# Moving fill matmuls, attention masks, state decay and output splits within the gated-delta stage of a two-layer streaming trunk

### What does this kernel compute?

```python
def step(s, inp):                       # gated delta rule, in chunks
    qc, kc, vc, gc, bc = inp
    gcum = jnp.cumsum(gc, axis=-1)
    diff = gcum[..., :, None] - gcum[..., None, :]
    decay = jnp.where(tril_incl, jnp.exp(jnp.where(tril_incl, diff, 0.0)), 0.0)
    kb = kc * bc[..., None]
    m = jnp.where(strict, jnp.einsum('bhid,bhjd->bhij', kb, kc) * decay, 0.0)
    rhs = jnp.concatenate([kb * jnp.exp(gcum)[..., None], vc * bc[..., None]], axis=-1)
    sol = lax.linalg.triangular_solve(eye + m, rhs, left_side=True, lower=True, unit_diagonal=True)
    w, u = sol[..., :dk], sol[..., dk:]
    v_new = u - jnp.einsum('bhid,bhdv->bhiv', w, s)
    att = jnp.einsum('bhid,bhjd->bhij', qc, kc) * decay
    o = (jnp.einsum('bhid,bhdv->bhiv', qc * jnp.exp(gcum)[..., None], s)
         + jnp.einsum('bhij,bhjv->bhiv', att, v_new))
    g_last = gcum[..., -1]
    k_end = kc * jnp.exp(g_last[..., None] - gcum)[..., None]
    s = jnp.exp(g_last)[..., None, None] * s + jnp.einsum('bhjd,bhjv->bhdv', k_end, v_new)
    return s, o
# o = (rms_norm(o, norm_g) * silu(z)) @ w_o
```

### What was edited?

It changes only where things stand in each engine's order in a GDN body, plus one copy cut into two:

- TensorE: the part between the `ks`/`qs` matmuls and the `tw` matmuls is taken out of the steps t = 2 and t = 3; one part more stands behind the last `o` matmuls and one more behind the state updates of the running streams. Two waits at t = 1 are dropped.
- ScalarE: `from_state` stands ahead of `new_values` at t = 0 too; the Silu of the next head's fourth convolution comes at t = 2, not t = 3.
- VectorE: the clearing of `d_s` and `attention(1)` move to the end of the doubling levels; the fourth convolution moves one step earlier; `decay_stream(0)` moves into t = 2; `outputs(t)` goes ahead of the state update; `new_stream(0)` goes behind the normalisation of `d_o`; the split of a gated output (`split_hidden`) now follows its own gate, so that the order is gate 0, split 0, gate 1, split 1.
- VectorE: the copy `c_P5` of level 5 covers two quarters of the partitions with one instruction each, not all with one.

```diff
--- before.py
+++ after.py
@@ -1003,7 +1003,7 @@
 
         LEVEL_PARTS = {1: (18, 19, 21), 2: (21, 22, 24), 3: (24, 25, 26), 4: (26, 27, 28), 5: (28, 29, 30),
                        6: (30, 31, 32)}
-        SEQ_PARTS = ((32, 33, 34, 35), (35, 35, 36, 37), (37, 38, 39, 40), (40, 41, 42, 42))
+        SEQ_PARTS = ((32, 33, 34, 35), (35, 35, 36, 37), (37, 37, 38, 39), (39, 39, 40, 40))
         QUADS = [slice(ROWS * q, ROWS * (q + 1)) for q in range(NROW)]
 
         def gdn_start(s_half):
@@ -1190,8 +1190,6 @@
                         pe.wait_ge(gdn["u"].sem, gdn["u"].at(s, after(LEVELS - 1, 1)))
                     else:
                         pe.wait_ge(gdn["state"].sem, gdn["state"].at(s, t - 1))
-                    if t == 1:
-                        pe.wait_ge(gdn["a"].sem, gdn["a"].at(s, 0))
                     both = d_s.rearrange("p v n -> p (v n)")
                     pe.matmul(ks, d_kq[:, 0, col(t)], both, start=True, stop=True)
                     pe.matmul(qs, d_kq[:, 1, col(t)], both, start=True, stop=True)\
@@ -1199,7 +1197,6 @@
                     if t == 1:
                         pe.wait_ge(d_sld.sem, d_sld.at(s))
                         pe.wait_ge(gdn["km"].sem, gdn["km"].at(s))
-                        pe.wait_ge(gdn["o"].sem, gdn["o"].at(s, t - 1))
                         for a in range(2):
                             for r in range(2):
                                 for j in range(NROW):
@@ -1231,13 +1228,13 @@
                 for v in range(2):
                     mm = pe.matmul(tw[:, col(v)], d_U[:, unit(v, PT), :], d_ws[:, v, :], start=True, stop=True)
                 mm.then_inc(gdn["tw_mm"].sem, gdn["tw_mm"].by)
-                parts(42, 43)
+                parts(40, 41)
                 pe.wait_ge(gdn["vn"].sem, gdn["vn"].at(s, PT))
                 pe.wait_ge(gdn["o"].sem, gdn["o"].at(s, PT - 1))
                 for v in range(2):
                     mm = pe.matmul(o[:, col(v)], d_at[:, unit(v, PT), :], d_vn[:, v, :], start=True, stop=True)
                 mm.then_inc(gdn["o_mm"].sem, gdn["o_mm"].by)
-                parts(43, 44)
+                parts(41, 43)
                 pe.wait_ge(gdn["ke"].sem, gdn["ke"].at(s, PT))
                 pe.wait_ge(gdn["state"].sem, gdn["state"].at(s, PT - 1))
 
@@ -1249,7 +1246,7 @@
                         mm = pe.matmul(msc[:, j, 2 * P * v:2 * P * (v + 1)], d_ke[two, v, :],
                                        d_vx[two, v, :, :].rearrange("p r n -> p (r n)"), start=True, stop=True)
                 mm.then_inc(gdn["ssu_mm"].sem, gdn["ssu_mm"].by)
-                parts(44, 48)
+                parts(43, 48)
                 pe.wait_ge(gdn["on"].sem, gdn["on"].at(s))
                 pe.wait_ge(gdn["s_new"].sem, gdn["s_new"].at(s, 1))
                 for v in range(2):
@@ -1399,16 +1396,13 @@
                     for v in range(2):
                         ins = act.activation(d_vn[:, v, :], msc[:, 2, col(v)], ACT.Copy, scale=num("beta", t, v))
                     ins.then_inc(gdn["vn"].sem, gdn["vn"].by)
+                act.wait_ge(gdn["att"].sem, gdn["att"].at(s, 1))
                 for t in range(PT):
-                    if t == 0:
-                        new_values(t)
-                        act.wait_ge(gdn["att"].sem, gdn["att"].at(s, 1))
-                        from_state(t)
-                    else:
-                        from_state(t)
-                        new_values(t)
+                    from_state(t)
+                    new_values(t)
+                    if t:
                         squares(t - 1)
-                    if t == 3:
+                    if t == 2:
                         conv_end(3)
                 from_state(PT)
                 new_values(PT)
@@ -1562,7 +1556,8 @@
                     if lv < SMALL:
                         ins = dve.tensor_tensor(c_P[:, v], bank5(v, 0), small_mask(lv), ALU.mult)
                     elif lv == SMALL:
-                        ins = dve.tensor_copy(c_P5[:, v], bank4(v, 0, slice(0, P)))
+                        for q in (QUADS[1], QUADS[3]):
+                            ins = dve.tensor_copy(c_P5[q, v], bank4(v, 0, q))
                     else:
                         q = slice(2 * ROWS, P)
                         ins = dve.tensor_copy(c_P6[q, v], bank4(v, 0, q, 0, 2 * ROWS))
@@ -1597,13 +1592,13 @@
                             d_km, d_kq[:, :, SEQ:TOK].unsqueeze(1).broadcast_to([P, 2, 2, P]),
                             cs[:, C_PCOL:C_PCOL + 2 * P].rearrange("p (r n) -> p r n", r=2).unsqueeze(2)
                               .broadcast_to([P, 2, 2, P]), ALU.mult).then_inc(gdn["km"].sem, gdn["km"].by)
-                    if lv == 3:
-                        dve.memset(d_s, 0.0).then_inc(gdn["s_zero"].sem, gdn["s_zero"].by)
-                        attention(0)
+                    if lv in (3, 6):
+                        attention(lv // 6)
                     if lv in (1, 2):
                         convolve(1, range(2 * lv - 2, 2 * lv))
                     if lv in (4, 5):
                         convolve(2, range(2 * lv - 8, 2 * lv - 6))
+                dve.memset(d_s, 0.0).then_inc(gdn["s_zero"].sem, gdn["s_zero"].by)
 
                 def key_ends(t):
                     dve.wait_ge(gdn["kt"].sem, gdn["kt"].at(s))
@@ -1655,15 +1650,19 @@
                     dve.scalar_tensor_tensor(out=d_og[v], in0=pair[v], scalar=nrm[:, 2:3], in1=d_z[v],
                                              op0=ALU.mult, op1=ALU.mult)\
                        .then_inc(gdn["og"].sem, gdn["og"].by)
+                    split_hidden(dve, d_og[v], i, v, s, gdn)
                 for t in range(PT):
                     key_ends(t)
                     less_old(t)
                     if t == 0:
-                        attention(1)
-                    if t in (1, 2):
-                        convolve(3, range(2 * t - 2, 2 * t))
+                        convolve(3, range(0, 2))
+                    if t == 1:
+                        convolve(3, range(2, CONV))
+                    if t == 2:
+                        decay_stream(0)
                     if t == 3:
                         less_old(PT)
+                    outputs(t)
                     dve.wait_ge(gdn["su_mm"].sem, gdn["su_mm"].at(s, t))
                     if t == 0:
                         dve.wait_ge(gdn["s_zero"].sem, gdn["s_zero"].at(s))
@@ -1674,26 +1673,22 @@
                                                        scalar=num("egl", t, v), in1=msc[:, 0, col(v)],
                                                        op0=ALU.mult, op1=ALU.add)
                     ins.then_inc(gdn["state"].sem, gdn["state"].by)
-                    outputs(t)
                 key_ends(PT)
-                decay_stream(0)
                 decay_stream(1)
                 dve.wait_ge(gdn["vn"].sem, gdn["vn"].at(s, PT))
                 spread_values()
                 outputs(PT)
                 dve.wait_ge(gdn["osq"].sem, gdn["osq"].at(s, NU - 1))
                 dve.tensor_scalar(d_os, d_os, 1.0 / P, RMS_EPS, ALU.mult, ALU.add).then_inc(gdn["oss"].sem, gdn["oss"].by)
-                new_stream(0)
                 dve.wait_ge(gdn["ostd"].sem, gdn["ostd"].at(s))
                 dve.reciprocal(d_ors, d_ors).then_inc(gdn["ors"].sem, gdn["ors"].by)
                 dve.wait_ge(gdn["ors"].sem, gdn["ors"].at(s))
                 flat_o = d_o.rearrange("p t v n -> p (t v) n")
                 dve.tensor_tensor(flat_o, flat_o, bc(d_ors, P), ALU.mult).then_inc(gdn["on"].sem, gdn["on"].by)
+                new_stream(0)
                 new_stream(1)
-                for v in range(2):
-                    gate_outputs(v)
-                for v in range(2):
-                    split_hidden(dve, d_og[v], i, v, s, gdn)
+                gate_outputs(0)
+                gate_outputs(1)
             for hf in range(2):
                 gdn_in_line(hf, body)
                 dve_down(dve, ("gdn", 0), proj_start(hf), ALPHA if hf == 0 else 1.0, stats=hf == 1)
```

### Where does the old version spend its time?

One profiled execution on the slowest core, in us unless ns is written; L12 is line 12 of the kernel. 1 busy time (PEld: TensorE's weight loads), 2 busy tenths in 40 slices (PEclk: granted clock), 3 DMA queues, 4 the chain that ended last, 5 costly groups with the idle time before them and its releaser, 6 DMA issues.

```text
span 3209.0 us, 61353 instructions
## 1 busy us (share of the span) xinstructions
PE 3035.0 (95%) x25670; PEld 2902.1 (90%) x25670; DVE 1344.0 (42%) x1911; ACT 1010.5 (31%) x1746; POOL 997.1 (31%) x412
## 2 busy tenths in 40 slices
PE   8999998998899999899999889999999888999997
PEld 8999997887899999899999888888988778999997
DVE  3212253335621313631222667776376656312126
ACT  2111126333331111432211355544354433321112
POOL 3333343221433333433333421111311104333332
PEclk9999998999899999999999889999999988999998
DMA  3222221222122222122222112121212111222222
GB/s 132 73 79 79 77 82 46 81 74 82 56 75 74 76 83 73 59 79 75 78 79 79 60 41 69 62 69 63 66 63 69 62 43 53 79 73 74 85 73 78
DMA packets 62315, 230.57 MB, mean 72 GB/s; under 512 B 8257, under 2 KB 10177, under 8 KB 58754
## 3 DMA queue, kind: packets, MB, share of 16 engines
q1 hardware_dynamic: 56898, 200.27, 19.0%
q10 hardware_dynamic: 5184, 26.74, 2.2%
HBM read 209.76 MB, written 17.22 MB: 71 GB/s over the span
## 4 chain that ended last, share of the span: by engine, by line
PE 69%; issue 21%; DVE 4%; POOL 4%; ACT 2%; POOLq 0%; DVEq 0%; ACTq 0%
PE gem L228 60%; PE gem L531 4%; POOL wl L283 3%; POOL xl L481 1%; PE msc L423 1%; PE msc L683 1%; PE msc L691 1%; DVE work L392 0%; PE msc L416 0%; PE msc L516 0%; ACT x L436 0%; DVE work L882 0%; DVE work L885 0%; ACT xh L434 0%; ACT small L1343 0%
## 5 line engine op out<-in xcount | busy, mean ns | idle before, releaser
L283 POOL TENSOR_TENSOR wl<-raw,wh 128x1024 fp32r<-128x1024 f32 x368 | 934.2, 2539 | 2112.1 <-ACT wh L246 2112.1
L246 ACT CAST wh<-raw 128x1024 fp32r<-128x1024 f32 x368 | 386.4, 1050 | 1424.0 <-PE gem L228 1402.3
L228 PE MATMUL gem<-xh,wh 128*128 128x320 f32 x2688 | 612.7, 309 | 5.0 <-POOL wl L283 5.0
L228 PE MATMUL gem<-xl,wh 128*128 128x320 f32 x2688 | 612.6, 309 | 0.0
L228 PE MATMUL gem<-xh,wl 128*128 128x320 f32 x2688 | 612.3, 309 | 0.0
L228 PEld LDWEIGHTS gem<-xh,wh 128*128 128x128 f32 x2688 | 449.0, 188 | 5.9 <-ACT work L329 5.4
L228 PEld LDWEIGHTS gem<-xh,wl 128*128 128x128 f32 x2688 | 449.5, 188 | 0.0
L228 PEld LDWEIGHTS gem<-xl,wh 128*128 128x128 f32 x2688 | 449.3, 188 | 0.0
L350 DVE TENSOR_TENSOR work<-work,gem 128x640 f32<-128x640 f32 x88 | 72.3, 821 | 877.8 <-PE gem L228 840.8
L228 PE MATMUL gem<-hh,wh 128*128 128x320 f32 x1792 | 408.8, 309 | 2.1 <-issue 2.1
L228 PE MATMUL gem<-hl,wh 128*128 128x320 f32 x1792 | 408.6, 309 | 0.0
(11 more groups left out here) (256 smaller groups left out, 2829.3 us busy)
## 6 DMA issues: line engine op xcount, KB each, us to landing
raw<-wstream SPq DMA_DIRECT2D x368, 512.0 KB, 3.5
work<-gdn_s ACTq DMA_DIRECT2D x8, 1024.0 KB, 4.9
gdn_s_out<-work ACTq DMA_DIRECT2D x8, 1024.0 KB, 4.0
work<-gla_s ACTq DMA_DIRECT2D x4, 1024.0 KB, 5.7
gla_s_out<-work ACTq DMA_DIRECT2D x4, 1024.0 KB, 3.9
x<-x_in SPq DMA_DIRECT2D x2, 1280.0 KB, 8.0
y_out<-x SPq DMA_DIRECT2D x8, 320.0 KB, 2.2
gdn_p_out<-work ACTq DMA_DIRECT2D x8, 128.0 KB, 4.1
```

The costliest lines, as they stand in the source:

```text
L228: mm = pe.matmul(gem[:, par, s, 0:HALF], w, r[:, k, s * HALF:(s + 1) * HALF], start=(k == 0 and n == 0), stop=(k == kts - 1 and n == 2))
L246: act.copy(wh[:, par, :], raw[:, par, :]).then_inc(hi_ready.sem, hi_ready.by)
L283: pool.tensor_tensor(wl[:, par, :], raw[:, par, :], wh[:, par, :].bitcast(F32), ALU.subtract)\
```

### What were the times without the change?

| | |
|---|---|
| time, median of 3 runs | 3208.41 us (3205.28 to 3211.07) |
| time of the profiled execution | 3211.07 us |
| span of the profiled execution | 3209.0 us |
| granted TensorE clock, mean | 0.973 |
| TensorE matmul busy | 3035.0 us, 95% |
| VectorE busy | 1344.0 us, 42% |
| ScalarE busy | 1010.5 us, 31% |
| GpSimd busy | 997.1 us, 31% |
| chain that ended last | TensorE 69%, issue 21%, VectorE 4%, GpSimd 4%, ScalarE 2% |

### What was expected?

TensorE was taken to bound the kernel. Costs of 0.6 + 1.3 us less 0.3 us gave 1.6 us a body, some 12 us over seven or eight bodies: 3220 us, between 3203 and 3233 us.

### Did it help?

New time over old: 1.0108, so slower.

| | before | after |
|---|---|---|
| time, median | 3207.79 us (4 runs, 3205.28 to 3211.07) | 3241.93 us (4 runs, 3240.8 to 3243.6) |
| span of the profiled execution | 3209.0 us | 3243.9 us |
| granted TensorE clock, mean | 0.973 | 0.967 |
| VectorE busy | 1344.0 us | 1365.0 us |

The ratio of after to before is 1.0108 (95% interval 1.0092 to 1.0125): slower by 34 us.

A forecast was written before the change was run, and what follows sets the result against it.

The forecast's parts named there:

- transposes start about 1.7 us later, of which 1.3 us stays: Next head's second transposes, behind the second gate: split 0 between the gates starts them 1.7 us later, 1.3 us staying per body.
- 3 us for the second gate: End of a body on VectorE: with split 0 between the gates, the second gate ends about 3 us later than before.
- The absorption: Behind the next head's second transposes: of their start about 1.7 us later, only 1.3 us a body stays.
- Held by GpSimd: Split 0 between the gates: its cast, 2.54 us before the change, would again be held to the end of GpSimd's subtraction.
- The start of the four steps: Ahead of the first state product: second head's attention (0.81 us) and clearing of the state leave about 0.6 us per body.
- The expected gain: TensorE waits ahead of the stream updates (7.8 us) and fifth step (6.0 us), together 13.8 us, filled from t = 2 and 3.
- two gaps of about 1 us a body: Steps t = 2 and 3, where fill is taken out: two idle gaps of about 1 us, paid back by the earlier tail.
- 0.3 us a body earlier: Output transposes: the first stream update, 1.22 us, behind the normalisation eats most of the tail's gain; 0.3 us remains per body.
- The strongest way to a faster kernel: Cast not held, second gate in time, the 13.8 us of waits vanish: about 3195 us; faster by over 0.2% had chance 0.18.

### Why the prediction named the right place and missed the size

The prediction was 3220 us, 3203 to 3233 us; the kernel took 3241.93 us against 3207.79 us. Slower was right, the size was not.

**Main cause: a split between the two gates.** The next head's second transposes overwrite the PSUM pair that gate 1 reads. In the changed order VectorE runs gate 0, cast 0, subtraction 0 and only then gate 1, and subtraction 0 (L920) meets a running GpSimd subtraction: 2.86 us instead of 0.83 us. With both gates put back ahead of both splits the changed kernel took 3216.38 us, 1.0015 times the kernel before; with this order alone put into the kernel before, it took 3233.61 us, 1.0062 times. So this one piece makes most of the 1.0108.

**The step that failed: the price of that order, "transposes start about 1.7 us later, of which 1.3 us stays".** The prediction saw the place and put it at 1.3 us a body; it cost 3.5 to 3.7 us in most bodies. Three things were mis-sized.

- The delay. Behind the output transposes the second transposes start after 3.86 us in the kernel before and after 5.93 us in the changed one: 2.1 us later. But 1.0 us of gain that the prediction did not hold is in that figure: a next body's part 0 no longer waits for GpSimd's low part (five waits of 1.1 us before, none after), because GpSimd now begins 1.16 us ahead of the output transposes, not 0.14 us. With the gates put back, the second transposes start after 2.88 us. So the order itself delays them by 3.05 us. The numbers that the prediction went by ask for more than its 1.7 us, and than its 3 us for the second gate: the cast held to 2469.60 us, then 0.83 us of subtraction and 0.84 us of gate, end at 2471.3 us, 4.1 us behind the gate's end of 2467.15 us.
- The absorption. The prediction let the parts behind absorb 0.4 us. They absorb nothing: in the third body, where the clock stayed at 1.00, the output transposes to the k products take 18.25 us, before 16.14 us, so all of the 2.1 us stays.
- The clock, which no term held. Behind four of the five waits of 2.9 us the granted clock fell to 0.50, and from the second transposes to the k products it then took 13.67 to 13.86 us instead of 12.27 us before and 12.32 us in the third body. That is 1.4 to 1.6 us a body. Why the clock stayed up in the third body is open.

Together the distances from the output transposes to the k products grew from 16.13 to 19.79 us in the body whose timeline is shown, and by 19 us in all six bodies that follow a gate directly.

**Held by GpSimd: right in kind, wrong in the instruction.** The prediction had the cast held. In the changed kernel the cast slips in ahead of GpSimd's start (0.49 us) and the subtraction is held. The hold lasts to the end of the GpSimd instruction in either case: the cast ends 0.35 us behind it in the kernel before, the subtraction 0.7 us behind it after. With GpSimd's work moved behind gate 1 and the order kept, the subtraction took 0.83 us, TensorE waited 0.84 us, the clock stayed at 1.00, and the kernel came down to 3230.21 us. The Trainium skill says of this, in "SBUF — State Buffer", section "Who interferes with whom", that a VectorE instruction with two SBUF inputs contends with a GpSimd instruction that reads SBUF, and that one with at most one SBUF input, outside the two-port modes, does not. The traces agree: L920 reads two SBUF tiles and took 2.86 us; the gates, which read one PSUM and one SBUF tile, took 0.84 us each beside a running GpSimd subtraction. The cast and the small copies read one SBUF tile and were held all the same (2.54 us and 2.39 us), so by this rule they ran in a two-port mode; no run here shows the mode itself.

**The start of the four steps: half seen.** The prediction gave 0.6 us a body, for the second head's attention and the clearing of the state ahead of the first state product. In the bodies at full clock this cost 0.3 us in most (5.54 us from level 6 to the state product, before 5.20 us). What was not foreseen lies in the steps: they take 22.20 us where they took 21.63 us. The fourth convolution now begins at t = 0, its first instruction is a copy of 24 columns, and GpSimd is at work:

```profile
2459.67 2.39 POOL L283 TENSOR_TENSOR wl<-raw,wh 128x1024 fp32r<-128x1024 f32 x1 [15.08 <-ACT wh L246]
2459.94 2.15 DVE L1432 COPY work<-hist 128x24 f32<-128x24 f32 x1
...
2464.54 0.70 PE L1194 MATMUL msc<-work 128*128 128x256 f32 x2 [1.00 <-DVE work L1672]
```

The copy takes 2.15 us (0.17 us in the kernel before), the state update behind it is late, and TensorE waits 1.00 us. With both the gates and this start put back the kernel took 3213.74 us, 1.0003 (0.9984 to 1.0022), not to be told from 1.0015 (0.9998 to 1.0031) with the gates alone. So the start costs about what its moves bring elsewhere: with it put back, 9.5 us of waits at the start of the steps went, and 6.0 us ahead of the fifth step and 3.3 us ahead of the output transposes came.

**The expected gain went into new waits.** The prediction took the fill from t = 2 and 3 as the remedy for both waits, 7.8 and 6.0 us. Both vanished. But the second came back, with 6.0 us, when the start of the steps was put back and the fill left where the change had put it. What had removed it is, by the timeline, ScalarE's Silu of the fourth convolution, now at t = 2. And the fill is not new work. At t = 2 and 3 it covered VectorE's 0.61 us between two products, and there 11.3 us of waits appeared (sixteen of 0.7 us). The prediction had expected two gaps of about 1 us a body there, so this was right in kind. Nothing was gained in the steps by taking the part out: at t = 2 the next product starts 1.82 us behind the state product, where it started 1.83 us behind it with the part in between. The output transposes were to come 0.3 us a body earlier, net of a first stream update of 1.22 us (the line the prediction read this from is the second update's, which takes the same time); from the first state product to them it takes 7.7 us more over the eight bodies, so about 1 us a body later. The level-5 copy in two pieces was not in the sum. Each piece takes 0.29 us, as long as the one instruction before; levels 1 to 5 take 3.0 us more, and TensorE's new waits for that copy are 2.9 us. No run put this copy back alone.

**The strongest way to a faster kernel** was a cast that is not held, which was to leave only the 13.8 us of gain, 3195 us. The cast was not held, and it did not help, because the next instruction was held instead.

### What carries over to other kernels?

Before putting work of one engine between two instructions that another engine waits for, look at what runs beside it: a VectorE instruction of 0.83 us cost 2.86 us beside a GpSimd one, and even a copy of 16 columns cost 2.39 us. Do first what frees a buffer for TensorE, and the bookkeeping behind it. A wait of TensorE of nearly 3 us can cost more than its length: the matmuls behind four of five such waits ran partly at half the clock, for 1.4 to 1.6 us more. Fill moved from one gap to another is a gain only if the first gap did not need it. And before crediting a wait's end to fill, look at what it waits for: here one of two waits was ScalarE's, and went with a move on ScalarE.

### What was not expected of the hardware?

- A 2.90 us wait of TensorE (busy 1.10 us from 2492 to 2496 us) was followed by 4 us at a granted clock of 0.59. Of five waits of that length one (busy 1.30 us from 2067 to 2071 us) was followed by no fall at all (1.00). With the order alone put into the kernel before, all five waits of 2.3 us were followed by a fall; with GpSimd's work moved behind gate 1, none of the five of 0.84 to 0.88 us was.
- A VectorE cast, copy or subtraction of two SBUF tiles that starts while a GpSimd subtraction runs ends with it or shortly behind it, whatever its own size: 2.15 us for 24 columns, 2.39 us for 16 (both within 0.05 us of GpSimd's end), 2.54 us for a cast of 640 (0.35 us behind), 2.86 us for a subtraction of 640 (0.7 us behind). The gates, which read PSUM, were not held (1.68 us for two). Shifting the GpSimd instruction moved the hold to the next VectorE instruction that could be held.
- Where two GpSimd subtractions run back to back, a cast that began 0.5 us ahead of the first one's end took 0.87 us, while the subtraction behind it took the whole hold of the second (2.88 us).
